# RWKV mixer in a diffusion trunk: last scores ahead of the first opening product, packing ahead of the root, the tail of the inverses on two engines, the second corner inside the scan

## The chip, the cores and the metric

The kernel runs on one NeuronCore of a Trainium2 chip, as one launch. The metric is the device time of one execution in microseconds; lower is better. Engines are named as in the profile: PE (TensorE, with PEld for its weight loads), DVE (VectorE), ACT (ScalarE), POOL (GpSimd) and SP (SyncE, which issues DMAs).

## What is computed

A two-layer backbone over 256 latent tokens and 256 context tokens of width 2048. Layer 0 projects the normalised tokens once, runs differential attention on one half of the columns and a bidirectional RWKV-7 mixer on the other, projects back and applies a squared-ReLU MLP; layer 1 is a Conformer convolution and an MLP. All is float32. The change lies in the RWKV mixer, whose core in the reference is a recurrence over tokens, in each of two directions, for 16 heads of 64 columns:

```python
def step(S, inp):
    w_t, k_t, v_t, kk_t, a_t = inp[:5]
    S = (S * w_t[:, :, None, :]
         - jnp.einsum('bhvk,bhk->bhv', S, kk_t)[..., None] * (kk_t * a_t)[:, :, None, :]
         + v_t[..., None] * k_t[:, :, None, :])
    return S, (jnp.einsum('bhvk,bhk->bhv', S, inp[5]) if emit else None)
```

Afterwards each head's output is centred, divided by its deviation, scaled, given a bonus term and multiplied by a gate (`rwkv7_readout`).

## The kernel before, in words

The program is one stream of instructions per engine, ordered by hand; engines meet through counting semaphores (`wait_ge` on one, `then_inc` on the other). Stages follow each other; the mixer (functions `rwkv_pool`, `rwkv_act`, `rwkv_dve`, `rwkv_pe`) stands between attention and the output projection. It makes eight passes (`HEADS = 8`), each for two heads in both directions, so four instances (`inst`; direction `d = inst // 2`, half `h = inst % 2`). On ACT, DVE and PE the passes are written out one after the other (`body`); only POOL, which loads the next pass's inputs once values, decay products and key products of the last are made (semaphores `v`, `z_ps`, `a_ps`), loops.

Tokens are cut into four chunks of 128 (two of context, two latent), and the recurrence over a chunk becomes matrix work. A pass has two parts.

*Inverse.* For each chunk `c`, PE makes four score products (`scores`, L1607 and L1608) in PSUM banks given by `SCB`, and waits only where a bank's older scores are not yet masked; DVE masks them into SBUF (`mask_scores`, L1335 for context, L1332 for latent chunks). Then 16 triangular 128x128 matrices are inverted, in two groups `b` (context, latent). Each is handled as two 64x64 diagonal blocks and a corner. ACT packs a group's diagonal blocks (`packed`, L1049, two instructions of 64x512); PE opens an accumulation with an identity product (`opened`, L1617). Then come `NS = 12` steps `k`, alternating between the groups, two for each of six levels: DVE masks the group's sum (`masked(k)`, L1346 at level 0, L1349 later) and transposes it (L1352); PE adds the update (`update(k)`, L1649); ACT copies the sums (`level_values`, L1062). So `masked(k)` waits for `update(k - 2)`. For the last level PE does the transposing (`turn_last`, L1660) and ACT the copy (`last_turned`, L1067). Beside these, PE makes two corner products (`corners`, L1635) right behind the first update, and between the steps DVE and PE finish the last pass's readout: variance (L1709), reciprocals of the deviation (`group_scale`, L1375, at k = 1), normalising, affine, bonus and gate (gate products L1715 and L1716 on PE behind update 1), and start on the next pass's keys and queries.

The inverse's tail: ACT copies the inverted blocks into the matrix `tt` (`own_blocks`, L1074, two instructions for each group); PE multiplies for the corner (`corner_half`, L1672) and turns blocks (`corner_turn`, L1684), for group 0 and then 1; ACT and DVE copy the results out (`half_product`, L1081; `turned_blocks`, L1357); `corner` (L1697), on PE inside the scan's first step, makes the corners, and ACT and DVE each copy one half of them (`corner_out`, L1086 and L1362).

*Scan.* Four steps, one a chunk. PE makes right-hand sides (L1759, L1786), ACT copies them (L1110), PE multiplies with `tt` (L1807, the solve), DVE adds (L1464), PE makes the state (L1818, L1819), DVE scales it (L1474, L1477). In the gaps the next pass's inputs are made: rates, decays, key norm, decay sums, and on DVE the value shift (`shift_value`, three instructions, L1228 to L1236) and the decayed keys (`decayed_keys`, L1277 and L1279).

The readout's deviation is on ACT at the start of the next pass (`deviation`): a square (L1040), then a root (L1042), which needs another activation table; the load shows as ACT_TABLE_LOAD. The order of PE around the change was:

```python
scores(x, c, first)
if c == 2 and not first:
    variance(x.last())
if c == 2:
    opened(x, 0)
```

so the scores of chunk 3 stand behind the first opening product, which waits for `packed(x, 0)` on ACT, which stands behind `deviation`.

Of the kernel before, what the change touches and what calls it, by code (L numbers as in the profile page):

```python
# [24 lines left out]
HEADS = 8  # L25
# [210 lines left out]
def build_trunk(nc, a, out):  # L236
    with ExitStack() as top:
# [759 lines left out]
        def rwkv_act(act, steps, attention):  # L997
# [39 lines left out]
            def deviation(x):  # L1037

                act.wait_ge(W["om"], x.n(1, 1))
                nc.scalar.activation(rw["t12"][:, 0, 0:SEQ], rw["o"][:, :], ACT.Square).then_inc(W["sqo"], 1)  # L1040
                act.wait_ge(W["epi_ps"], x.n(3, 3))
                nc.scalar.activation(rw["t12"][:, 0, SEQ:TOK], ps[:, EPI, SEQ:TOK], ACT.Sqrt, scale=1.0 / HD, bias=epsc[:, 1:2]).then_inc(W["sqo"], 1)  # L1042
# [26 lines left out]
            def own_blocks(x, b):  # L1069

                act.wait_ge(W["z_lev"], x.n(NS, NS - 1 + b))
                for e in range(2):
                    h = own_half(e)
                    ins = nc.scalar.activation(rw["tt"][h, 2 * b:2 * b + 2, :, h].rearrange("p c i s -> p i c s"),  # L1074
                                               ps[h, ZB[b], :].rearrange("p (i c s) -> p i c s", c=2, s=HB), ACT.Copy)
                ins.then_inc(W["zz"], 1)
# [6 lines left out]
            def corner_out(x, b):  # L1083

                act.wait_ge(W["off_ps"], x.n(8, 7 + b))
                nc.scalar.activation(rw["tt"][own_half(1), 2 * b:2 * b + 2, 2:4, late_half(1)].rearrange("p c i s -> p i c s"),  # L1086
                                     ps[own_half(1), GB[b], 0:4 * HB].rearrange("p (i c s) -> p i c s", c=2, s=HB), ACT.Copy).then_inc(W["off_a"], 1)

            def inverse(x):

                packed(x, 0)
                packed(x, 1)
                corners(x, 0)
                corners(x, 1)
                for k in range(NT_DVE):
                    level_values(x, k)
                last_turned(x, 0)
                last_turned(x, 1)
                own_blocks(x, 0)
                own_blocks(x, 1)  # L1100
                half_product(x, 0)
                half_product(x, 1)
                corner_out(x, 0)
                corner_out(x, 1)

            def scan(x, last):

                for c in range(4):
                    act.wait_ge(W["rh_ps"], x.n(4, c + 1))
                    nc.scalar.activation(rw["rh"][:, :, :].rearrange("p (d h) s -> p h d s", d=2),  # L1110
                                         ps[:, 0:2, 0:2 * HD].rearrange("p h (d s) -> p h d s", d=2),
                                         ACT.Copy).then_inc(W["rh"], 1)
                    if c == 0:
                        if not last:
                            rates(x.next())
                    elif c == 1:
                        if not last:
                            decays(x.next())
                            key_norm(x.next())
                    elif c == 2:  # L1120
                        if not last:
# [7 lines left out]
            def body(x, first, last):  # L1129
                if not first:  # L1130
# [17 lines left out]
            body(Pass(0, HEADS - 1), False, True)  # L1148
            deviation(Pass(0, HEADS - 1))
# [61 lines left out]
        def rwkv_dve(dve, steps, attention):  # L1211
# [141 lines left out]

            def turned_blocks(x, b):

                dve.wait_ge(W["off_ps"], x.n(8, 4 + 2 * b))
                V.tensor_copy(rw["zt"][:, b, :, :], ps[:, MB[b], 0:4 * HB].rearrange("p (j s) -> p j s", s=HB)).then_inc(W["off_d"], 1)  # L1357

            def corner_out(x, b):

                dve.wait_ge(W["off_ps"], x.n(8, 7 + b))
# [46 lines left out]
            def inverse(x, first, last):  # L1408
# [5 lines left out]
                masked(x, 0)  # L1414
                mask_scores(x, 3)
                for k in range(1, NS):
# [31 lines left out]
                if not last:  # L1448
                    shift_key(x.next(), 2)
                    shift_query(x.next(), 2)  # L1450
                turned_blocks(x, 0)
                turned_blocks(x, 1)
                corner_out(x, 0)
                corner_out(x, 1)
                if not last:
                    dve.wait_ge(W["bv"], x.n(1, 1))
                    for part in range(3):
                        shift_value(x.next(), part)

            def scan(x, last):  # L1460

                for c in range(4):
# [16 lines left out]
                    dve.wait_ge(W["sp"], x.n(3, c + 1))  # L1479
                    if c == 0 and not last:  # L1480
                        decayed_keys(x.next())
# [58 lines left out]
        def rwkv_pe(pe, attention):  # L1540
# [123 lines left out]
            def corner_half(x, b):  # L1664

                pe.wait_ge(W["zz"], x.n(NS + 2, NS + 1 + b))
                for h in range(2):
# [20 lines left out]
            def corner(x, b):  # L1688

                pe.wait_ge(W["off_a"], x.n(6, 3 + b))  # L1690
                pe.wait_ge(W["off_d"], x.n(4, 1 + b))
# [32 lines left out]
            def inverse(x, first):  # L1724

                for c in range(4):
# [5 lines left out]
                    if c == 2:  # L1732
                        opened(x, 0)
# [17 lines left out]
                for b in range(2):  # L1751
                    corner_half(x, b)
                    corner_turn(x, b)
# [21 lines left out]
            def scan(x, last):  # L1775
# [5 lines left out]
                for c in range(4):  # L1781
# [21 lines left out]
                    if c % 2 == 0:  # L1803
                        pe.wait_ge(W["off_a"], x.n(6, 5 + c // 2))
                        pe.wait_ge(W["off_d"], x.n(4, 3 + c // 2))
# [19 lines left out]
                    if c == 0:  # L1825
                        if not last:
# [1124 lines left out]
```

## Time and profile before

| | us |
|---|---|
| median of 3 runs | 3269.04 (3264.67 to 3271.74) |
| profiled execution, its own time | 3263.43 |
| its span, first to last instruction | 3261.8 |
| busy in the span: PE / PEld / DVE / ACT / POOL | 3021.5 / 2491.8 / 2191.4 / 1253.5 / 216.6 |
| mean granted TensorE clock | 0.970 of full speed |

The page of the profile lists these sums for the whole kernel, most of which is dense matrix products outside the mixer. Of PE's share of the chain that ended last, the line of those products (L445) has 46% of the span. For the mixer one has to ask for stretches of time: the stage runs from about 744 to 1286 us. In a timeline each row is a run of like instructions: its start, its length, engine and line, what it writes and reads, their number, and in brackets how long the engine stood idle before and which instruction released it. PEclk is the granted clock as a share of 2.4 GHz; 0.5 is the lower of two levels, 1.2 GHz.

### The profile page before, as it was taken

The numbers are of one execution on the slowest core, as the hardware profiler recorded it, in microseconds if no ns is written. First come the engines' busy times: TensorE is split into PE (matmuls) and PEld (weight loads), VectorE is DVE, ScalarE is ACT, GpSimd is POOL, SyncE is SP. The second block draws the span as 40 slices with busy tenths as digits, with TensorE's granted clock in tenths as the row PEclk, the third lists the DMA queues.
The fourth block names the chain that finished last, engine by engine and source line by source line (L and its number), as shares of the span: only waits on it lengthen the run. The fifth ranks groups of instructions, "written<-read, shape, count | busy, mean of one in ns | idle before, by whom it ended". The sixth has DMA issues, their size and how long they took to land.

```text
span 3261.8 us, 49969 instructions
## 1 busy us (share of the span) xinstructions
PE 3021.5 (93%) x20896; PEld 2491.8 (76%) x20896; DVE 2191.4 (67%) x2720; ACT 1253.5 (38%) x1446; POOL 216.6 (7%) x394
## 2 busy tenths in 40 slices
PE   4999999787888887999999999999889899999999
PEld 2588987446667766788888888799867788888887
DVE  2687766477777775578787787759974555555554
ACT  1322221264444443434344444334543433434342
POOL 1000000001000100012212121100000000000000
PEclk8799999899999998999999999999989999999999
DMA  9976987790000031668888887755305556555553
GB/s 332 354 273 231 324 289 243 277 343 22 12 14 13 22 67 50 225 228 284 291 291 288 278 302 274 264 167 183 104 6 178 167 192 193 187 187 194 193 181 129
DMA packets 306012, 640.58 MB, mean 196 GB/s; under 512 B 19035, under 2 KB 23937, under 8 KB 303585
## 3 DMA queue, kind: packets, MB, share of 16 engines
q1 hardware_dynamic: 269280, 529.94, 48.0%
q0 software_dynamic: 28384, 94.76, 8.9%
q10 hardware_dynamic: 8128, 12.72, 1.1%
q8 instruction: 166, 2.72, 0.3%
q14 instruction: 54, 0.44, 0.0%
HBM read 623.81 MB, written 13.40 MB: 195 GB/s over the span
## 4 chain that ended last, share of the span: by engine, by line
PE 82%; DVE 9%; DMA 4%; ACT 3%; issue 1%; ACTq 0%; SPq 0%; POOLq 0%; DVEq 0%
PE ps L445 46%; PE ps L463 15%; PE ps L465 7%; DMA raw<-in_ada_w_dram 3%; PE ps L2371 2%; DVE rw_mb L1349 1%; DVE rw_mt L1352 1%; PE ps L382 1%; PE ps L1807 1%; PE ps L1759 1%; PE ps L1607 1%; PE ps L1608 1%; ACT rw_tt L1074 1%; DVE rw_scl L1332 1%; PE ps L1649 1%
## 5 line engine op out<-in xcount | busy, mean ns | idle before, releaser
L422 DVE TENSOR_TENSOR split_lo<-raw,split_hi 128x2048 fp32r<-128x2048 f32 (+1 forms) x372 | 849.8, 2286 | 495.2 <-ACT split_hi L410 487.7
L410 ACT ACTIVATE split_hi<-raw 128x2048 fp32r<-128x2048 f32 x368 | 702.2, 1912 | 1175.4 <-PE ps L445 837.2
L463 PE MATMUL ps<-xa,split_hi 128*128 128x512 f32 x2048 | 720.6, 397 | 6.7 <-ACT xa L617 6.7
L465 PE MATMUL ps<-xa,split_lo 128*128 128x256 f32 x2048 | 573.6, 280 | 0.0
L463 PEld LDWEIGHTS ps<-xa,split_hi 128*128 128x128 f32 x2048 | 384.3, 188 | 100.8 <-ACT xa L617 7.7
L445 PE MATMUL ps<-split_hi,hT_hi 128*128 128x512 f32 x1024 | 399.5, 390 | 0.0
L445 PE MATMUL ps<-split_hi,hT_lo 128*128 128x512 f32 x1024 | 398.4, 389 | 0.0
L445 PE MATMUL ps<-split_lo,hT_hi 128*128 128x512 f32 x1024 | 398.4, 389 | 0.0
L465 PEld LDWEIGHTS ps<-xa,split_lo 128*128 128x128 f32 x2048 | 386.6, 189 | 0.2
L445 PEld LDWEIGHTS ps<-split_hi,hT_hi 128*128 128x128 f32 x1024 | 192.2, 188 | 41.6 <-issue 1.8
L445 PEld LDWEIGHTS ps<-split_hi,hT_lo 128*128 128x128 f32 x1024 | 192.3, 188 | 40.1
L445 PEld LDWEIGHTS ps<-split_lo,hT_hi 128*128 128x128 f32 x1024 | 192.2, 188 | 39.3
L445 PE MATMUL ps<-xa,split_hi 128*128 128x256 f32 x1024 | 184.7, 283 | 3.8 <-ACT xa L617 3.8
L445 PE MATMUL ps<-split_hi,xa 128*128 128x512 f32 x512 | 162.5, 397 | 18.2 <-ACT xa L2096 11.7
L1936 DVE SCALAR_TENSOR_TENSOR line<-line,cvec 128x512 f32<-128x512 f32 x160 | 119.9, 750 | 70.7 <-DMA line<-in_ada_w_dram 65.0
L445 PEld LDWEIGHTS ps<-xa,split_hi 128*128 128x128 f32 x1024 | 159.7, 192 | 4.3 <-ACT xa L617 4.3
L445 PE MATMUL ps<-mx_hi,split_hi 128*128 128x512 f32 (+1 forms) x448 | 158.6, 354 | 0.0
L445 PE MATMUL ps<-mx_hi,split_lo 128*128 128x512 f32 (+1 forms) x448 | 157.4, 351 | 0.0
L445 PE MATMUL ps<-mx_lo,split_hi 128*128 128x512 f32 (+1 forms) x448 | 157.4, 351 | 0.0
L445 PE MATMUL ps<-xa,split_lo 128*128 128x256 f32 x512 | 144.9, 283 | 0.0
L382 PE MATMUL ps<-raw,s 128*32 128x512 f32 x512 | 86.3, 770 | 62.5 <-DMA raw<-in_ada_w_dram 57.4
L752 DVE SCALAR_TENSOR_TENSOR line<-gate,s,line 128x512 f32<-128x512 f32 x161 | 120.8, 750 | 27.9 <-DMA gate<-in_ada_w_dram 15.8
(385 smaller groups left out, 4489.6 us busy)
## 6 DMA issues: line engine op xcount, KB each, us to landing
raw<-in_mlp_w_dram SPq DMA_DIRECT2D x256, 1024.0 KB, 5.4
raw<-in_ada_w_dram SPq DMA_DIRECT2D x64, 1024.0 KB, 9.6
raw<-in_mix_in_w_dram SPq DMA_DIRECT2D x48, 1024.0 KB, 5.5
raw<-in_conv_pw_w_dram SPq DMA_DIRECT2D x48, 1024.0 KB, 5.4
gate<-in_ada_w_dram SPq DMA_DIRECT2D x172, 256.0 KB, 5.0
line<-in_ada_w_dram POOLq DMA_DIRECT2D x171, 256.0 KB, 5.1
late<-in_ada_w_dram POOLq DMA_DIRECT2D x85, 256.0 KB, 5.1
tmpa<-in_ada_w_dram SPq DMA_DIRECT2D x84, 256.0 KB, 4.8
```

Source lines behind the costliest of these rows:

```text
L382: mm = pe.matmul(ps[32 * kk:32 * kk + 32, ADA_ACC[acc], :], s32[:, c * CHUNK + kk, :], raw[:, c, kk, :], start=(c == 0), stop=(c == NCH - 1))
L410: nc.scalar.activation(split_hi[:, c, :, 0:n], raw[:, c, :, 0:n], ACT.Copy).then_inc(hi_done, 1)
L422: nc.vector.tensor_tensor(split_lo[:, c, :, 0:n], raw[:, c, :, 0:n], split_hi[:, c, :, 0:n], ALU.subtract).then_inc(lo_done, 1)
L445: mm = pe.matmul(dst, l, r, start=(first and i == 0 and opens), stop=(last and i == 2), skip_group_check=True)
L463: pe.matmul(ps[:, base + j, :], split_hi[:, c, kk, j * P:(j + 1) * P], both, start=(k == 0), stop=False, skip_group_check=True)
L465: mm = pe.matmul(ps[:, base + j, 0:SEQ], split_lo[:, c, kk, j * P:(j + 1) * P], xa_hi[:, k, :], start=False, stop=(k == KT - 1), skip_grou ...
L752: nc.vector.scalar_tensor_tensor(out=acc, in0=piece[n % M_BUF], scalar=scale, in1=acc, op0=ALU.mult, op1=ALU.add).then_inc(macc_ok, 1)
L1074: ins = nc.scalar.activation(rw["tt"][h, 2 * b:2 * b + 2, :, h].rearrange("p c i s -> p i c s"), ps[h, ZB[b], :].rearrange("p (i c s) -> p ...
L1332: ins = V.tensor_tensor(rw["scl"][:, c - 2, inst, :].rearrange("p (q t) -> p q t", q=4), ps[:, SCB[n], :].rearrange("p (q t) -> p q t", q= ...
L1349: V.tensor_tensor(out, ps[:, ZB[b], :].rearrange("p (d j s) -> p d j s", d=2, s=HB), m, ALU.mult).then_inc(W["mb"], 1)
L1936: nc.vector.scalar_tensor_tensor(out=acc, in0=lpiece[n % L_BUF], scalar=scale, in1=acc, op0=ALU.mult, op1=ALU.add).then_inc(macc_ok, 1)
L2371: mm = pe.matmul(ps[:, j // 2, (j % 2) * SEQ:(j % 2 + 1) * SEQ], diag[:, t % DIAG_SLOTS, j, :], gpad[:, KT - PE_F + j, t:t + SEQ], start=( ...
```

## The change

On PE, `opened(x, 0)` moves behind all four groups of scores; `corner_turn(x, 1)` and `corner(x, 1)` move into the scan. On ACT the deviation is split in square and root, with `packed(x, 0)` between them; each `last_turned` moves next to its level's copy; `own_blocks` keeps one half and `corner_out` moves into the scan. DVE gets the other half of `own_blocks`, masks all scores before level 0, and does `corner_out(x, 1)`, the value shift and the decayed keys in other places of the scan. No DMA is added or moved.

```diff
 ACT
-            def deviation(x):
+            def deviation_squares(x):
 
                 act.wait_ge(W["om"], x.n(1, 1))
                 nc.scalar.activation(rw["t12"][:, 0, 0:SEQ], rw["o"][:, :], ACT.Square).then_inc(W["sqo"], 1)
+            def deviation(x):
+
                 act.wait_ge(W["epi_ps"], x.n(3, 3))
...
             def own_blocks(x, b):
 
                 act.wait_ge(W["z_lev"], x.n(NS, NS - 1 + b))
-                for e in range(2):
-                    h = own_half(e)
-                    ins = nc.scalar.activation(...)
-                ins.then_inc(W["zz"], 1)
+                h = own_half(0)
+                nc.scalar.activation(...).then_inc(W["zz"], 1)
...
             def inverse(x):
 
-                packed(x, 0)
                 packed(x, 1)
                 corners(x, 0)
                 corners(x, 1)
                 for k in range(NT_DVE):
                     level_values(x, k)
-                last_turned(x, 0)
-                last_turned(x, 1)
+                    if k >= NT_DVE - 2:
+                        last_turned(x, k - (NT_DVE - 2))
                 own_blocks(x, 0)
                 own_blocks(x, 1)
                 half_product(x, 0)
                 half_product(x, 1)
-                corner_out(x, 0)
-                corner_out(x, 1)
... scan, behind the copy of the right-hand side
                     if c == 0:
+                        corner_out(x, 0)
                         if not last:
                             rates(x.next())
+                        corner_out(x, 1)
... body
                 if not first:
+                    deviation_squares(x.last())
+                packed(x, 0)
+                if not first:
                     deviation(x.last())
                 inverse(x)
 DVE
+            def own_blocks(x, b):
+
+                dve.wait_ge(W["z_lev"], x.n(NS, NS - 1 + b))
+                h = own_half(1)
+                V.tensor_copy(rw["tt"][h, 2 * b:2 * b + 2, :, h].rearrange("p c i s -> p i c s"),
+                              ps[h, ZB[b], :].rearrange("p (i c s) -> p i c s", c=2, s=HB)).then_inc(W["off_d"], 1)
... inverse
-                masked(x, 0)
                 mask_scores(x, 3)
-                for k in range(1, NS):
+                for k in range(NS):
                     masked(x, k)
...
                     shift_query(x.next(), 2)
+                own_blocks(x, 0)
+                own_blocks(x, 1)
                 turned_blocks(x, 0)
+                corner_out(x, 0)
                 turned_blocks(x, 1)
-                corner_out(x, 0)
-                corner_out(x, 1)
-                if not last:
-                    dve.wait_ge(W["bv"], x.n(1, 1))
-                    for part in range(3):
-                        shift_value(x.next(), part)
... scan, behind the state
+                    if c == 0:
+                        corner_out(x, 1)
                     if c == 0 and not last:
+                        dve.wait_ge(W["bv"], x.n(1, 1))
+                        for part in range(3):
+                            shift_value(x.next(), part)
+                    if c == 1 and not last:
                         decayed_keys(x.next())
 PE
             def corner_half(x, b):
 
                 pe.wait_ge(W["zz"], x.n(NS + 2, NS + 1 + b))
+                pe.wait_ge(W["off_d"], x.n(6, 1 + b))
... inverse
                     if c == 2 and not first:
                         variance(x.last())
-                    if c == 2:
-                        opened(x, 0)
+                opened(x, 0)
                 update(x, 0)
...
-                for b in range(2):
-                    corner_half(x, b)
-                    corner_turn(x, b)
+                corner_half(x, 0)
+                corner_turn(x, 0)
+                corner_half(x, 1)
... scan
                     if c == 0:
                         corner(x, 0)
-                        corner(x, 1)
+                        corner_turn(x, 1)
... behind the state and outputs of the step
                     if c == 0:
+                        corner(x, 1)
                         if not last:
                             decays(x.next(), 0)
```

The counts of the semaphores `off_ps` and `off_d` in the waits are adapted to the new orders.

## Rows read from the trace of the kernel before

**Rows 1.** Busy time by stretch, the fourth pass: us, engines PE to POOL, PEclk, DMA share.
```profile
945.00:1012.00 67.00, 57.24 (x909) 46.02 (x909) 49.66 (x100) 30.15 (x55) 4.77 (x8) 0.97 0.05 15
```

**Rows 2.** Timeline of PE, third pass: start, us, line, op, count [idle before <-releaser].
```profile
886.98 1.12 PE L1617 MATMUL ps<-rw_zz,ident_t 128*128 128x512 f32 x2 [1.72 <-ACT rw_zz L1049]
...
890.07 0.97 PE L1649 MATMUL ps<-rw_zz,rw_mt 64*64 64x64 f32 x26
...
893.04 1.12 PE L1617 MATMUL ps<-rw_zz,ident_t 128*128 128x512 f32 x2 [1.07 <-ACT rw_zz L1049]
...
895.59 0.70 PE L1715 MATMUL ps<-rw_sg,rw_gup 128*128 128x256 f32 x2
...
897.45 1.15 PE L1649 MATMUL ps<-rw_zz,rw_mt 64*64 64x64 f32 x32 [0.54 <-DVE rw_mt L1352]
```

**Rows 3.** Timeline of DVE, third pass.
```profile
884.03 2.48 DVE L1332 TENSOR_TENSOR rw_scl<-ps,rw_smask 128x512 f32<-128x512 f32 x4
...
893.02 0.69 DVE L1346 TENSOR_TENSOR rw_mb<-rw_zz,rw_lmask 128x512 f32<-128x512 f32 x1 [1.33 <-ACT rw_zz L1049]
...
893.75 0.71 DVE L1352 STREAM_TRANSPOSE rw_mt<-rw_mb 128x512 f32<-128x512 f32 x1
...
894.38 1.73 DVE L1375 RECIPROCAL rw_t<-rw_t 128x128 f32<-128x128 f32 x2
...
897.62 0.68 DVE L1349 TENSOR_TENSOR rw_mb<-ps,rw_lmask 128x512 f32<-128x512 f32 x1
...
899.26 0.68 DVE L1349 TENSOR_TENSOR rw_mb<-ps,rw_lmask 128x512 f32<-128x512 f32 x1
```

**Rows 4.** Timeline of ACT, third pass.
```profile
883.26 1.28 ACT L1042 ACT_TABLE_LOAD   x1
...
885.30 0.47 ACT L1042 ACTIVATE rw_t<-ps,epsc 128x256 f32<-128x256 f32 x1 [0.76 <-PE ps L1709]
...
885.67 1.25 ACT L1049 ACTIVATE rw_zz<-rw_scc 64x512 f32<-64x512 f32 x2
```

**Rows 5.** Busy time by stretch, the last scores of the fourth pass.
```profile
953.20:958.00 4.80, 4.78 (x20) 3.07 (x20) 2.79 (x5) 0.00 (x0) 0.00 (x0) 0.64 0.00 0
```

**Rows 6.** Timelines of PE and of DVE, fourth pass.
```profile
953.22 1.13 PE L1617 MATMUL ps<-rw_zz,ident_t 128*128 128x512 f32 x2 [1.72 <-ACT rw_zz L1049]
...
960.52 0.69 DVE L1346 TENSOR_TENSOR rw_mb<-rw_zz,rw_lmask 128x512 f32<-128x512 f32 x1 [1.33 <-ACT rw_zz L1049]
```

**Rows 7.** List of waits in the mixer: total us, times, longest.
```profile
POOL rw_rkv L942 <- PE ps L1556: 187.9, 6, 44.8
...
PE ps L1672 <- ACT rw_tt L1074: 4.8, 16, 0.4
```

**Rows 8.** Timeline of DVE, first pass.
```profile
758.60 2.44 DVE L1332 TENSOR_TENSOR rw_scl<-ps,rw_smask 128x512 f32<-128x512 f32 x4
...
765.07 0.69 DVE L1349 TENSOR_TENSOR rw_mb<-ps,rw_lmask 128x512 f32<-128x512 f32 x1
```

**Rows 9.** Timelines of PE and of ACT, the fourth pass's tail of the inverse.
```profile
980.88 2.08 PE L1649 MATMUL ps<-rw_zz,rw_mt 64*64 64x64 f32 x64
...
982.07 2.41 ACT L1074 ACTIVATE rw_tt<-ps 64x512 f32<-64x512 f32 x4 [0.44 <-PE ps L1649]
```

**Rows 10.** Timeline of DVE, third pass's scan.
```profile
920.52 0.68 DVE L1228 TENSOR_TENSOR rw_kd<-rw_rkv 128x512 f32<-128x512 f32 x1
...
922.42 0.42 DVE L1464 TENSOR_TENSOR rw_ru<-ps,rw_ru 128x256 f32<-128x256 f32 x1
...
924.42 0.81 DVE L1277 TENSOR_SCALAR rw_kd<-rw_a,rw_cur 128x1024 f32<-128x1024 f32 x1
...
925.27 1.23 DVE L1279 TENSOR_TENSOR rw_kd<-rw_kd,rw_k 128x1024 f32<-128x1024 f32 x1
...
932.34 0.42 DVE L1464 TENSOR_TENSOR rw_ru<-ps,rw_ru 128x256 f32<-128x256 f32 x1 [2.56 <-PE ps L1807]
```

**Rows 11.** Timeline of PE, last pass's scan.
```profile
1254.95 1.10 PE L1807 MATMUL ps<-rw_ru,rw_tt 128*128 128x64 f32 x8 [0.89 <-ACT rw_ru L1110]
```

More of the change, by code:

```diff
@@ L1071, in own_blocks @@
                 act.wait_ge(W["z_lev"], x.n(NS, NS - 1 + b))
-                for e in range(2):
-                    h = own_half(e)
-                    ins = nc.scalar.activation(rw["tt"][h, 2 * b:2 * b + 2, :, h].rearrange("p c i s -> p i c s"),
-                                               ps[h, ZB[b], :].rearrange("p (i c s) -> p i c s", c=2, s=HB), ACT.Copy)
-                ins.then_inc(W["zz"], 1)
+                h = own_half(0)
+                nc.scalar.activation(rw["tt"][h, 2 * b:2 * b + 2, :, h].rearrange("p c i s -> p i c s"),
+                                     ps[h, ZB[b], :].rearrange("p (i c s) -> p i c s", c=2, s=HB), ACT.Copy).then_inc(W["zz"], 1)
             def half_product(x, b):
@@ L1083, in corner_out @@
             def corner_out(x, b):
-                act.wait_ge(W["off_ps"], x.n(8, 7 + b))
+                act.wait_ge(W["off_ps"], x.n(8, 6 + 2 * b))
                 nc.scalar.activation(rw["tt"][own_half(1), 2 * b:2 * b + 2, 2:4, late_half(1)].rearrange("p c i s -> p i c s"),
@@ L1148, in rwkv_act @@
             body(Pass(0, HEADS - 1), False, True)
+            deviation_squares(Pass(0, HEADS - 1))
             deviation(Pass(0, HEADS - 1))
@@ L1352, in masked @@
                     V.transpose(rw["mt"][:, b, :, :].rearrange("p j s -> p (j s)"), rw["mb"][:, b, :, :].rearrange("p j s -> p (j s)")).then_inc(W["mt_d"], 1)
+            def own_blocks(x, b):
[3 more added lines that the diff above has]
+                              ps[h, ZB[b], :].rearrange("p (i c s) -> p i c s", c=2, s=HB)).then_inc(W["off_d"], 1)
             def turned_blocks(x, b):
-                dve.wait_ge(W["off_ps"], x.n(8, 4 + 2 * b))
+                dve.wait_ge(W["off_ps"], x.n(8, 4 + 3 * b))
                 V.tensor_copy(rw["zt"][:, b, :, :], ps[:, MB[b], 0:4 * HB].rearrange("p (j s) -> p j s", s=HB)).then_inc(W["off_d"], 1)
             def corner_out(x, b):
-                dve.wait_ge(W["off_ps"], x.n(8, 7 + b))
+                dve.wait_ge(W["off_ps"], x.n(8, 6 + 2 * b))
                 V.tensor_copy(rw["tt"][own_half(0), 2 * b:2 * b + 2, 0:2, late_half(0)].rearrange("p c i s -> p i c s"),
@@ L1690, in corner @@
                 pe.wait_ge(W["off_a"], x.n(6, 3 + b))
-                pe.wait_ge(W["off_d"], x.n(4, 1 + b))
+                pe.wait_ge(W["off_d"], x.n(6, 3 + 2 * b))
                 for h in range(2):
@@ L1804, in scan @@
                         pe.wait_ge(W["off_a"], x.n(6, 5 + c // 2))
-                        pe.wait_ge(W["off_d"], x.n(4, 3 + c // 2))
+                        pe.wait_ge(W["off_d"], x.n(6, 4 + c))
                     for inst in range(4):
```

## The prediction

> **What bounds it now.** The change touches one stage, the RWKV mixer, which runs as eight passes (one per pair of heads) between about 744 and 1286 us. I read the mean granted clock first, then the busy times by pass. In the fourth pass no engine is full: PE 57.2, DVE 49.7, ACT 30.2 of 67 us, DMA 5%, POOL 4.8 [rows 1]. So the pass is a chain that hops between engines, and what counts is the waits on it. The timelines of the third pass show where. On PE, the first opening product (L1617, 886.98) sits 1.72 us behind ACT's packing, and the last group of score products stands behind it on PE; the second opening product waits again, 1.07 us, for the second packing [rows 2]. On DVE, the first level (L1346) is done before the last score masks, and the second starts 1.33 us late at 893.02 [rows 3]. On ACT, the reason is order: table load, a 0.76 us wait for the variance, the root, and only then the packing at 885.67, though the scores that it packs were masked when the third mask group began, at 884.03 [rows 4, 3]. The last view is the list of waits: at the inverse's tail PE stands 0.3 us on average, twice a pass, for ACT's copies of the own blocks [rows 7].
>
> **Front of the inverse (passes 2 to 8).** PE is free at 886.98 - 1.72 = 885.26; opening product and last scores take 890.07 - 886.98 = 3.09 us together [rows 2]. In the new order they run without a wait, scores first, to 888.35. The banks of those scores are free in time: they need masks up to the tenth score, done about 1.3 us after 884.03. ACT packs from 884.15 to 885.4 (1.25), then table load 1.28 and root 0.47 end at 887.2 [rows 4]; nobody asks for the root before DVE's reciprocals.
> DVE: the third mask group starts at 884.03 and the fourth follows directly; at 2.44 each, the better price of a group, they end at 888.9 [rows 3, 8]. Level 0 (0.69 + 0.71) ends at 890.25; meanwhile ACT's second packing (1.25) ends at 890.2, so level 1 runs at once, to 891.65, reciprocals 1.65 to 893.3, then DVE's own pace (about 1.6 a level: 897.62 to 899.26) would bring the level of k=4 at 896.5 instead of 899.26 [rows 3].
> PE: the opening product is over at 888.35, so PE now stands 1.9 us for level 0: this is the wait that takes the old one's place, and corners, second opening product and update 1 are queued behind it. From 890.28: first update and corners 893.04 - 1.07 - 890.07 = 1.9, opening product 1.1, update 1 about 1.1, gate products 897.45 - 0.54 - 895.59 = 1.32, update 2 1.15 [rows 2], end 896.8. So PE, not DVE, releases k=4, at 896.85. Gain 2.4 us per pass; bounds 1.5 (every product of that PE run pays a small gap) and 2.8 (DVE's pace). Seven passes: **16.8**.
>
> **The clock.** In the third pass the granted clock stays at 1.00. In the fourth it is 0.64 on average over 953.2 to 958.0, right after the same 1.72 us wait [rows 5], so about 3.5 of 4.8 us ran at 1.2 instead of 2.4 GHz. The second pass and the sixth and seventh show 0.97 as the fourth does [rows 1], the third and fifth 1.00, and the eighth falls only in its scan: four falls behind seven such waits. It costs 1.26: from first opening product to second level 960.52 - 953.22 = 7.30 [rows 6], against 893.02 - 886.98 = 6.04 [rows 2, 3]. That wait goes: 4 x 1.26 = **5.0** back. But the new wait ahead of update 0 is a little longer (1.9), so I expect falls there at least as often: five of the seven, and the first pass. There the price is up to half of 3.5 us, 1.7, since PE is the path behind it; down to 0 if the stretch lies in the wait. I take 1.5: 6 x 1.5 = **9.0** lost (bounds 0 and 8 x 1.7 = 13.6).
> The Trainium skill ("TensorE: Matmul & The Clock Gate", Part 1) warns of a clock that falls back only for idle gaps longer than any wait of this stage. The trace disagrees: four of seven waits of 1.72 us were followed by a fall [rows 5]. By the page there would be no new falls, and the sum would be 27.6 instead of 18.6.
>
> **First pass.** It has no root, no reciprocals and no gate products. Its last masks ended at 758.60 + 2.44 = 761.04, behind level 0; without that they end 1.35 earlier, at 759.7, level 0 is over at 761.1, and PE's 1.9 + 1.1 + 1.1 bring update 1's end to 765.2, where DVE's k=3 started at 765.07 before [rows 8, 2]. So nothing is gained, and some tenths are lost: **-0.3** (bounds 0 and -0.8).
>
> **Tail of the inverse.** ACT copied four quarter blocks in 2.41 us from 982.07 on [rows 9]. Now each engine copies two. ACT's take 0.60; DVE's kind is not in the trace: 0.60 as on ACT, or 0.68 as its masked level on twice the partitions [rows 9, 3]; I take 0.68, as the same engine's. Then block 0 is ready at 982.75, before PE ends its two updates at 982.96 [rows 9], and block 1 while PE turns block 0. Both waits go: 16 of them, 4.8 us in all [rows 7], so **4.8** (bounds 2.4 and 4.8). DVE is free for it only if its query shift is over by 982.05; cover gone would cost what it is late. The added wait on PE has nothing else late behind it. The turned block 1 and corner 1 change places, so PE's work up to the second step of the scan is the same. ACT's last turned block moves ahead of the last level's copy: PE runs the second turning product then, so 0.
>
> **Scan.** DVE: the value shift (920.52 to 922.42, 1.9) leaves its place ahead of the first sum; the second corner (0.42, as the sum of as many columns at 922.42) and that shift take the decayed keys' place (0.81 + 1.23), 0.3 longer, while PE's corner product, about 0.5, makes everything there later by as much. The decayed keys fit the 2.56 us before the third sum [rows 10]; without that cover each pass would pay up to 2.0. ACT's second corner waits behind the sigmoids, ahead of the next right-hand side, which PE delivers later than that corner. POOL's queue: its input loads wait for values and decay products; the latter came last [rows 7] and still do to some tenths; no DMA is added. So 0 (bounds -0.5 and +0.3 a pass).
> In the last pass nothing fills PE: it stood 0.89 us ahead of the first solve because ACT took the corners before the right-hand side [rows 11]. That order is turned: 0.9; and the corner product falls into the wait for the state: 0.4. Together **1.3** (bounds 0 and 1.5).
>
> **Sum.** 16.8 + 5.0 - 9.0 - 0.3 + 4.8 + 1.3 = 18.6 us. What follows the mixer starts when its last rows are ready, so I let it all come through. The profiled execution took 3263.4 us: 3244.8. The three timed runs have their median at 3269.0, 5.6 above it, and I forecast in their terms: 3250.4, **3250**. With every term at its good bound the gain is 33 us (3236), with every one at its bad bound about 0 (3269).
>
> **Rivals.**
> A: no new fall. For it: three of seven old waits passed without one. Against: the new wait is longer. The 9.0 stay: 3241. The page's rule named above would give this end too.
> B: the gain is given back in the levels. If the low clock lasts for two such stretches per pass, 7 us, half of it, 3.5, is lost eight times: 16.8 + 5.0 - 0.3 + 6.1 - 28 = -0.4, **3269**. The same end comes if the masks do not close up on DVE and the PE run decides as in the first pass. For: PE's update chain then has little slack. Against: in the fourth pass the clock was back within 4.8 us [rows 5].
> C: slower. The place is the same wait ahead of update 0: the clock stays low for the levels too, since there PE only answers DVE. Half the low time is lost where PE is the path, so with the 27.6 us of other gains spread over eight passes, 3.45 each, it decides from 7 us low per pass. At 10 us: 8 x 5 - 27.6 = +12.4, **3281**. Against: the levels ran at full clock before with waits of 0.3 to 0.5 on PE (0.54 at 897.45 [rows 2]).
>
> **Chances.** Forecast 0.60, A 0.20, B 0.13, C 0.07. About 0.2%, 6.5 us, is what a measurement of this kernel can tell from no change, so faster means below 3262.5: forecast and A, and the better edge of B: 0.82; same 0.11; slower 0.07. The range takes in A down to the good bounds, and leaves out most of B and C: **3236 to 3262**.
>
> **What would show it.** Right: in passes 2 to 8 no wait ahead of the first opening product, a wait near 1.9 us ahead of update 0 for DVE's level 0, the root behind the packing, L1349 of k=4 about 2.4 us earlier from the pass's scores, no wait of L1672, a pass of about 64 us. Wrong: a PE wait ahead of the last scores; the tail's copies on DVE starting late behind the query shift; a third sum on DVE late behind decayed keys; granted clock below 0.97 in the passes.

## The result and the profile after

The changed kernel takes 3245.74 us (median of 5 runs, 3242.09 to 3248.36) against 3266.20 for the kernel before (5 runs): a ratio of 0.9938, 95% interval [0.9924, 0.9952], 20.5 us. Faster by more than 0.2%, and within the range. The forecast was 3250, 18.6 us below the 3269.04 of the first three runs. The profiled execution took 3245.74, its span is 3244.1 (3261.8 before).

To compare passes I take the time from the first score product of one to that of the next; the whole mixer goes from the first score product of pass 1 to the first activation of the next stage.

| us | pass 1 | 2 | 3 | 4 | 5 | 6 | 7 | 8 | mixer |
|---|---|---|---|---|---|---|---|---|---|
| before | 62.35 | 67.19 | 66.24 | 67.51 | 66.24 | 67.55 | 67.42 | 71.08 | 535.58 |
| after | 61.96 | 63.37 | 64.66 | 64.68 | 64.69 | 65.02 | 64.86 | 65.80 | 515.04 |

The mixer gained 20.54 us, close to the change of the median, 20.46; the spans differ by 17.7 only because the mixer starts 1.6 us later in this profile and what follows it took 1.2 us more.

Timeline of PE in the third pass, after (start, length, line, operation, count, idle before):

```profile
881.98 0.70 PE L1723 MATMUL ps<-rw_t,rw_blk 128*128 128x256 f32 x2
882.60 0.71 PE L1620 MATMUL ps<-rw_kx,rw_bh 64*128 64x256 f32 x4
...
884.63 1.12 PE L1630 MATMUL ps<-rw_zz,ident_t 128*128 128x512 f32 x2
887.71 1.60 PE L1662 MATMUL ps<-rw_zz,rw_mt 64*64 64x64 f32 x26 [1.95 <-DVE rw_mt L1356]
...
889.39 1.58 PE L1648 MATMUL ps<-rw_bh,rw_kx 64*64 64x64 f32 x29
890.90 1.26 PE L1630 MATMUL ps<-rw_zz,ident_t 128*128 128x512 f32 x2
892.09 1.15 PE L1662 MATMUL ps<-rw_zz,rw_mt 64*64 64x64 f32 x32
```

The variance (L1723), the last scores and the opening product (L1630) run without a wait, where before stood 1.72 us [rows 2]. The wait is now 1.95 us, ahead of the first update (L1662), and that update takes 1.60 us for the 26 products that took 0.97 [rows 2]: PE is at its lower clock there, and for the 29 corner products (1.58). Timelines of ACT and DVE of the same stretch:

```profile
881.56 1.27 ACT L1052 ACTIVATE rw_zz<-rw_scc 64x512 f32<-64x512 f32 x2 [0.91 <-DVE rw_scc L1339]
882.85 1.28 ACT L1045 ACT_TABLE_LOAD   x1
884.14 0.47 ACT L1045 ACTIVATE rw_t<-ps,epsc 128x256 f32<-128x256 f32 x1
```

```profile
881.44 4.87 DVE L1336 TENSOR_TENSOR rw_scl<-ps,rw_smask 128x512 f32<-128x512 f32 x8
886.22 0.68 DVE L1350 TENSOR_TENSOR rw_mb<-rw_zz,rw_lmask 128x512 f32<-128x512 f32 x1
...
887.64 0.69 DVE L1350 TENSOR_TENSOR rw_mb<-rw_zz,rw_lmask 128x512 f32<-128x512 f32 x1
...
895.62 0.69 DVE L1353 TENSOR_TENSOR rw_mb<-ps,rw_lmask 128x512 f32<-128x512 f32 x1 [0.60 <-PE ps L1662]
```

ACT packs first, then loads the table and takes the root [rows 4]. DVE masks the eight latent scores in one run of 4.87 us, and the two groups' level 0 follows directly, without the 1.33 us of before [rows 3]. But the level of k=4 now waits 0.60 us for PE; it starts, at 895.62, 17.91 us after the pass's first score, against 18.97 before (899.26 less 880.29). The clock by pass, passes 1 to 4 (busy times, then PEclk, DMA share, GB/s):

```profile
752.40:814.30 61.90, 54.02 (x907) 45.65 (x906) 48.38 (x94) 27.71 (x51) 3.86 (x6) 0.98 0.05 15
814.30:877.70 63.40, 55.72 (x912) 45.86 (x912) 51.43 (x101) 29.39 (x53) 4.94 (x8) 1.00 0.05 16
877.70:942.40 64.70, 57.04 (x914) 47.19 (x914) 51.54 (x101) 29.38 (x53) 4.96 (x8) 0.97 0.05 15
942.40:1007.00 64.60, 57.00 (x912) 47.03 (x912) 51.53 (x101) 29.47 (x53) 4.95 (x8) 0.97 0.05 15
```

Pass 2 runs at 1.00, passes 3 to 7 at 0.97 (pass 8 adds the low clock of its scan); pass 1 shows 0.98 because its first scores still run at the lower clock that the stage ahead left. Within pass 3:

```profile
877.71:884.60 6.89, 6.89 (x66) 5.54 (x66) 6.15 (x15) 3.42 (x5) 0.00 (x0) 1.00 0.01 2
884.63:887.70 3.07, 1.13 (x3) 0.30 (x2) 3.04 (x6) 1.26 (x2) 0.00 (x0) 1.00 0.00 0
887.71:892.10 4.39, 4.39 (x67) 3.51 (x68) 4.32 (x7) 1.27 (x3) 0.00 (x0) 0.61 0.00 0
892.10:910.00 17.90, 14.97 (x387) 13.05 (x387) 15.79 (x36) 5.96 (x11) 1.09 (x2) 1.00 0.03 8
```

The low clock lies in the 4.4 us behind the wait, and nowhere else. The tail of the inverse on PE, DVE and ACT, third pass:

```profile
909.67 2.06 PE L1662 MATMUL ps<-rw_zz,rw_mt 64*64 64x64 f32 x64
911.68 0.51 PE L1686 MATMUL ps<-rw_tt,rw_ru 64*64 64x64 f32 x10
...
912.61 0.68 PE L1686 MATMUL ps<-rw_tt,rw_ru 64*64 64x64 f32 x16
```

```profile
910.84 0.69 DVE L1362 COPY rw_tt<-ps 64x512 f32<-64x512 f32 x1 [0.17 <-PE ps L1662]
911.77 0.69 DVE L1362 COPY rw_tt<-ps 64x512 f32<-64x512 f32 x1 [0.24 <-PE ps L1662]
...
923.31 0.42 DVE L1471 TENSOR_TENSOR rw_ru<-ps,rw_ru 128x256 f32<-128x256 f32 x1 [1.21 <-PE ps L1820]
...
926.50 1.23 DVE L1283 TENSOR_TENSOR rw_kd<-rw_kd,rw_k 128x1024 f32<-128x1024 f32 x1
928.10 0.42 DVE L1471 TENSOR_TENSOR rw_ru<-ps,rw_ru 128x256 f32<-128x256 f32 x1 [0.38 <-PE ps L1820]
```

```profile
910.84 0.59 ACT L1076 ACTIVATE rw_tt<-ps 64x512 f32<-64x512 f32 x1 [0.34 <-PE ps L1662]
911.77 0.59 ACT L1076 ACTIVATE rw_tt<-ps 64x512 f32<-64x512 f32 x1 [0.34 <-PE ps L1662]
```

Each engine copies one half of the blocks, and `corner_half` (L1686) starts when the updates end, without the waits of the 16 rows before [rows 7]. The last three rows of DVE are the scan: the third sum (L1471, 928.10) follows the decayed keys with 0.38 us of cover left of the 2.56 before [rows 10]. The end of the last pass on PE:

```profile
1238.58 1.08 PE L1820 MATMUL ps<-rw_ru,rw_tt 128*128 128x64 f32 x8
...
1246.42 0.66 PE L1799 MATMUL ps<-rw_sp,rw_kx 64*128 64x64 f32 x8 [0.84 <-DVE rw_sp L1484]
...
1249.50 0.42 PE L1831 MATMUL ps<-rw_vt,rw_kht 128*64 128x64 f32 x4
...
1253.29 0.66 PE L1799 MATMUL ps<-rw_sp,rw_kx 64*128 64x64 f32 x8
```

The first solve no longer waits 0.89 us [rows 11].

### The profile page after: what moved, and what is told of

It is laid out like the page before. It is cut to its first block, busy times and chain, and to the rows that moved or that the text cites. A ratio compares the mean times of both kernels' runs of the same rounds, so it can differ in the third digit from the quotient of the medians.

```text
span 3244.1 us, 49985 instructions
## 1 busy us (share of the span) xinstructions
PE 3021.5 (93%) x20896; PEld 2496.8 (77%) x20896; DVE 2202.5 (68%) x2736; ACT 1244.9 (38%) x1430; POOL 217.1 (7%) x394
## 4 chain that ended last, share of the span: by engine, by line
PE 83%; DVE 9%; DMA 4%; issue 2%; ACT 2%; ACTq 0%; SPq 0%; POOLq 0%; DVEq 0%
PE ps L445 46%; PE ps L463 15%; PE ps L465 7%; DMA raw<-in_ada_w_dram 3%; PE ps L2385 2%; PE ps L1662 2%; DVE rw_scl L1336 1%; DVE rw_mb L1353 1%; PE ps L382 1%; PE ps L1820 1%; PE ps L1772 1%; DVE rw_mt L1356 1%; DVE rw_scc L1339 1%; PE ps L1569 1%; DVE line L752 1%
## 5 line engine op out<-in xcount | busy, mean ns | idle before, releaser
L1662 PEld LDWEIGHTS ps<-rw_zz,rw_mt 64*64 64x64 f32 x3072 | 100.3, 138 | 56.5 <-DVE rw_mt L1356 53.4
```

What stands on the lines that cost most here:

```text
L1662: mm = pe.matmul(ps[own_half(e), ZB[b], j * HB:(j + 1) * HB], R["mt"][own_half(e), b, j, :], R["zz"][own_half(e), b, j, :], start=False, s ...
```

## The experiments

A pass "at full clock" is one whose PEclk is 1.00; a "fall" is a stretch of a pass at the lower clock. All ratios are against the kernel before, run on the same chip; the first four experiments share a chip, the next three another, and the repeats and the last a third, so medians of different groups are compared with care.

**Which part pays.** Four kernels take the change apart. First, on the kernel before, only the place of the packing on ACT:

```diff
+                    deviation_squares(x.last())
+                packed(x, 0)
+                if not first:
                     deviation(x.last())
                 inverse(x)
...
-                packed(x, 0)
                 packed(x, 1)
```

> The kernel before with one edit: ACT packs group 0 between the square and the root. Theory (the change's gain in the front is a mixture, and the packing's place is most of it): the first opening product waits some 0.2 us instead of 1.72, the second packing and level 1 come about 1.35 us earlier in seven passes, and the clock no longer falls behind the first opening product: 7 x 1.35 + 4 x 1.2 = about 14 us less than before, 3252 for a before of 3266. Rival (the order of PE and DVE carries the gain, as the forecast's sum has it): the last scores still stand behind the opening product, so no more than the wait itself is saved where PE is the path: below 5 us.

Second, the whole front on the kernel before (the edit above, `opened(x, 0)` behind all scores on PE, all masks ahead of level 0 on DVE):

> The kernel before with the whole front of the change (packing ahead of the root, last scores ahead of the first opening product, all masks ahead of level 0) and the old tail and scan. Theory: 2.3 us in seven passes, the four old clock falls (1.2 each) gone, six new ones (1.37 each) behind the wait ahead of update 0: 16.1 + 4.7 - 8.2 = 12.6 us less than before, no better than the packing alone. Rival: the front is worth its full 2.3 + old falls, 20 us, and the tail nothing.

Third, the kernel after with the front put back in its old order on all three engines, so tail and scan alone:

```diff
-                packed(x, 0)
-                if not first:
                     deviation(x.last())
+                packed(x, 0)
...
+                masked(x, 0)
                 mask_scores(x, 3)
-                for k in range(NS):
+                for k in range(1, NS):
...
-                opened(x, 0)
+                    if c == 2:
+                        opened(x, 0)
```

> The changed kernel with the front as before: only the tail of the inverse and the scan are changed. Theory: 0.6 us of waits at the tail in eight passes and 1.3 us in the last pass's scan, 6 us less than before (up to 8.5 if the last scan's clock also stays up longer, as in the changed kernel's profile). Rival: the corner product that moved behind the state costs its 0.5 us a pass and the tail's waits come back as DVE's copies: 0 to 2 us.

Fourth, the kernel after with only the two orders of PE and DVE put back (the last two hunks above):

> The changed kernel with the orders of PE and DVE at the front as before (first opening product ahead of the last scores, level 0 ahead of the last masks); packing ahead of the root, tail and scan stay. Theory: the sum of packing alone and tail, 14 + 6 = 20 us less than before, as good as the changed kernel (20.5), because the reorder's further 1 us a pass is paid back in clock falls behind its new wait. Rival: without the reorder 7 x 2.3 are lost, so it is 10 us or more slower than the changed kernel.

| kernel | median us | ratio | pass, us | mixer, us |
|---|---|---|---|---|
| packing's place alone | 3251.55 | 0.9949 [0.9936, 0.9963] | 64.77, no fall | 518.98 |
| whole front | 3252.34 | 0.9950 [0.9937, 0.9964] | 65.2, fall in passes 1 to 7 | 523.03 |
| tail and scan alone | 3257.50 | 0.9967 [0.9955, 0.9979] | 65.7, four falls | 528.94 |
| after, old orders on PE and DVE | 3244.68 | 0.9927 [0.9913, 0.9940] | 64.23, no fall | 514.24 |

Tail and scan are worth 6.6 us of the mixer (535.58 less 528.94), where my terms gave 4.8 + 1.3. The front is worth 12.55; 16.8 + 5.0 - 9.0 - 0.3 gave 12.5. But a mixer time is that of one execution: the last pass alone took 65.80 us in this profile of the kernel after and 62.14 in a second one. By the medians the front is worth 16.6 us, tail and scan 11.4, each within 4 or so either way, so neither agreement is as close as it looks. Passes 1 to 7, without that last scan, are steadier (449.2 and 450.0 in those two profiles). They took 464.5 us before, 450.3 with the packing's place alone, 454.5 with the whole front, 459.5 with tail and scan alone, 449.2 after and 447.3 with the old orders on PE and DVE. In them the place of the packing alone is worth 14.2 us, more than the 10.0 of the front with the two new orders; by the medians the two are level. The rival of the first experiment, below 5 us, is out. Timeline of PE with the packing's place alone, fourth pass:

```profile
952.13 1.13 PE L1623 MATMUL ps<-rw_zz,ident_t 128*128 128x512 f32 x2 [0.21 <-ACT rw_zz L1052]
953.18 0.71 PE L1613 MATMUL ps<-rw_kx,rw_bh 64*128 64x256 f32 x4
...
955.21 0.97 PE L1655 MATMUL ps<-rw_zz,rw_mt 64*64 64x64 f32 x26
...
958.23 1.12 PE L1623 MATMUL ps<-rw_zz,ident_t 128*128 128x512 f32 x2 [1.12 <-ACT rw_zz L1052]
```

The opening product still stands ahead of the last scores, but waits only 0.21 us; the update (L1655) stands behind scores that keep PE busy while DVE makes level 0, and the clock stays. The second wait stays too, 1.12 us, and this is what the new orders save and the fall eats. By the medians the new orders are worth nothing, 3244.68 without and 3245.74 with; by passes 1 to 7 they cost 1.9 us.

**Is it the wait, or what comes earlier?** If the corner products, which need nothing of DVE's level, stood ahead of update 0, they would fill half of the wait:

```diff
                 opened(x, 0)
-                update(x, 0)
                 corners(x, 0)
                 corners(x, 1)
+                update(x, 0)
                 opened(x, 1)
```

> The changed kernel with the two groups of corner products moved ahead of the first update, into the wait for level 0. Theory (a wait of 1.95 us makes the clock fall, one of 1.07 does not, and PE is the path behind it): the wait shrinks to about 1.05, none of the six falls behind it remains (6 x 1.37 = 8.2), and PE's run to update 2 is 0.9 shorter, of which DVE's pace leaves 0.35 (0.9 in the first pass): 8.2 + 7 x 0.35 + 0.9 = about 11 us less than the changed kernel, 31 less than before. Rival (the falls have another cause, such as the small products): only the path's 3.4 us.

It took 3235.59 us, ratio 0.9899 [0.9884, 0.9914]; the mixer 504.70, 30.9 less than before. Timeline of PE:

```profile
1009.45 1.12 PE L1630 MATMUL ps<-rw_zz,ident_t 128*128 128x512 f32 x2
1010.50 0.97 PE L1648 MATMUL ps<-rw_bh,rw_kx 64*64 64x64 f32 x32
1012.52 1.15 PE L1662 MATMUL ps<-rw_zz,rw_mt 64*64 64x64 f32 x32 [1.04 <-DVE rw_mt L1356]
```

The wait is 1.04; passes 2 to 7 run at 1.00 and take 62.9 to 63.1 (64.7 to 65.0 after, where they have a fall). This beats both kernels. But in it the corners are also earlier. So one kernel fills the wait with work that helps nobody: the corner products are made twice, into the same banks, and only the second ones are told to ACT (`False` leaves the signal out).

```diff
                 opened(x, 0)
+                corners(x, 0, False)
+                corners(x, 1, False)
                 update(x, 0)
                 corners(x, 0)
                 corners(x, 1)
```

> The changed kernel, in which the corner products are made once more, into the same places, inside the wait ahead of the first update; the rest is untouched, so nothing that the path waits for comes earlier. Theory: only the clock changes: the products end 1 us before level 0 is ready, the falls go, 6 x 1.37 = 8 us less than the changed kernel although PE does more. Rival (the cause is not the wait): no gain, or a loss of some tenths a pass.

It took 3240.05 us, ratio 0.9913 [0.9900, 0.9927], with 32 more products a pass than the kernel after:

```profile
1015.67 0.97 PE L1648 MATMUL ps<-rw_bh,rw_kx 64*64 64x64 f32 x32
1017.69 0.97 PE L1663 MATMUL ps<-rw_zz,rw_mt 64*64 64x64 f32 x26 [1.04 <-DVE rw_mt L1356]
...
1018.67 0.92 PE L1648 MATMUL ps<-rw_bh,rw_kx 64*64 64x64 f32 x29
```

The update behind the wait takes 0.97 again, and passes 2 to 6 take 63.2 instead of 64.7. Passes 1 to 7 took 442.2 us, 7 less than after. The median is 5.7 us below that of the kernel after, where 8 were expected, and the intervals of the two ratios overlap, so it is the passes that show it. The fall is what costs, and keeping PE at work avoids it; the corners' earlier place adds a quarter of a us a pass (63.17 to 62.92).

**Filling the wait whole.** The gate products also need nothing of the levels:

```diff
                 corners(x, 0)
                 corners(x, 1)
+                if not first:
+                    gates(x.last())
                 update(x, 0)
...
-                    if k == 1 and not first:
-                        gates(x.last())
-                    elif k == 8:
+                    if k == 8:
```

> As the kernel with the corners in the wait, and the two gate products there too (they only need the root). Theory: PE does not wait at all ahead of the first update (the update starts 0.2 us later than DVE would allow, hidden behind the reciprocals), no falls, DVE is the path: the same 31 us below before, within 2. Rival (a wait of 1.05 us still lets the clock fall in some passes): this one is 3 us or more faster than the one with the corners alone. Second rival (PE's later update 0 delays the levels): slower by up to 0.2 us a pass.

No wait is left ahead of update 0 in passes 2 to 8, and passes 2 to 6 take 62.9 to 63.0, as with the corners alone: what was a wait is now work, and the pass is no shorter. But it took 3240.18, ratio 0.9910 [0.9897, 0.9924], no better than the corners alone, and in its profiled execution pass 7 took 79.3. So it was run again, beside three others.

> The kernel with corners and gate products in the wait, again. Open is whether its median, 4.6 us above that of the corners alone, was one disturbed pass (a granted clock near 0.5 for some 35 us in pass 7 of the profiled execution) or belongs to it. Theory (passes are equal, 62.92 in both): within 2 us of the corners alone. Rival (the PE run without a wait brings long low stretches): again 4 us or more behind, with a pass well above 63 us.

> The kernel with the corners in the wait, again. Theory: 10 us less than the changed kernel on the same chip, passes of 62.9 us at full clock.

> The changed kernel again, on one chip with the three below, so that they can be set against each other. Theory: about 20 us less than before, six of seven passes with a clock fall behind the wait ahead of the first update.

> The changed kernel with the front orders of PE and DVE as before, again. Theory (the reorder's gain is paid back in clock falls): within 4 us of the changed kernel on the same chip, either way; passes of 64.2 us at full clock against 63.4 without and 64.7 with a fall. Rival: clearly slower, by 8 us or more.

| again | median us | ratio |
|---|---|---|
| corners and gates | 3243.32 | 0.9932 [0.9918, 0.9946] |
| corners alone | 3237.64 | 0.9907 [0.9893, 0.9922] |
| after | 3243.72 | 0.9929 [0.9916, 0.9942] |
| after, old orders on PE and DVE | 3244.16 | 0.9928 [0.9915, 0.9941] |

The last two agree once more: the new orders pay nothing as they stand. On one chip the corners alone are 6.1 us ahead of the kernel after, not the 10 that the first timings on two chips suggested (8.2 us by passes 1 to 7, 441.8 against 450.0). Corners and gates stay 5.7 us behind the corners alone, as the rival said, and pass 7 has most of it: 69.29 against 64.38. But its reason, a run of PE without a wait, is not what the trace shows. PE and POOL there, corners and gates:

```profile
1164.46 0.24 PE L1686 MATMUL ps<-rw_tt,rw_ru 64*64 64x64 f32 x1
1168.13 0.50 PE L1686 MATMUL ps<-rw_tt,rw_ru 64*64 64x64 f32 x10 [3.43 <-issue]
...
1169.74 1.97 PE L1772 MATMUL ps<-rw_vt,rw_scc 128*128 128x64 f32 x8
```

```profile
1159.45 0.89 POOL L664 DMA_DIRECT2D gate<-mod_scratch  x1 [8.88 <-DMA gate<-mod_scratch]
1168.39 0.89 POOL L664 DMA_DIRECT2D gate<-mod_scratch  x1 [8.05 <-DMA gate<-mod_scratch]
```

PE stands 3.43 us behind one corner product, with no wait that the profile shows ("issue"), then runs at half clock (1.97 us for products of 1.10). POOL is loading gate rows for a later stage in this pass, four accumulating transfers (DMAs that add to what lies at their target), and PE goes on as one of them ends (the next issue is at 1168.39). In the first profile of this kernel PE stood 2.61 us at the same line, to 1166.07, and POOL's next issue was at 1167.38; in the second one of the corners alone it stood 1.57 us, to 1164.52, and POOL's next issue was at 1164.58.

To tell place and transfer apart, the transfers were moved into pass 8:

```diff
+            load_gate_up(Pass(0, HEADS - 1))
             gate_bias(pool, 0, 2)
             for g in range(4):
                 gate_part(pool, 0, 0, 2, g)
-            load_gate_up(Pass(0, HEADS - 1))
```

> Edit: the kernel with corners and gate products ahead of the first update (3240.18 and 3243.32 us in its two timings), with one thing moved on POOL: the last pass's load of the gate's up-matrix ahead of the five transfers that fill the row of gates for a later stage (the bias row and four accumulating transfers, 8.5 us each). That load waits for the last pass's gate products, so the five transfers move from the seventh pass into the eighth. Question: what holds PE in the seventh pass, 1.6 to 3.4 us ahead of the corner products, with no wait that the profile shows. Theory: the accumulating transfers, beside which the stall was seen each time. Then the seventh pass shows no stall and no low clock and takes 62.9 us as passes 2 to 6 do; against the 69.3 and 79.3 us of its two profiles that is 6 us and more, and the time comes to that of the corners alone or better, 3234 to 3238 us, unless the stall moves into the eighth pass with the transfers (then 3240 to 3243 and a gap of issue there). Rival: the stall belongs to the place in the program (the instructions of that pass and how they are fetched) and not to the transfers; then the seventh pass shows it again, ahead of the corner products or nearby, with no transfer of POOL running, and the time stays at 3240 to 3243.

Pass 7 took 62.92, with no stall and PEclk 1.00. Now pass 8 has a stall of 0.90 us, in the middle of a solve. PE and POOL there:

```profile
1231.62 0.33 PE L1820 MATMUL ps<-rw_ru,rw_tt 128*128 128x64 f32 x2 [0.90 <-issue]
...
1236.55 1.97 PE L1820 MATMUL ps<-rw_ru,rw_tt 128*128 128x64 f32 x8 [0.48 <-ACT rw_ru L1108]
```

```profile
1221.89 0.90 POOL L664 DMA_DIRECT2D gate<-mod_scratch  x1 [8.50 <-DMA gate<-mod_scratch]
1231.08 0.88 POOL L664 DMA_DIRECT2D gate<-mod_scratch  x1 [8.28 <-DMA gate<-mod_scratch]
```

Again PE goes on near the end of a transfer (POOL's next issue is 0.54 us earlier). Behind it the next solve runs at half clock (1.97 us), and pass 8 takes 68.45 where the second run of corners and gates had 63.23; but every kernel here has some low clock in that scan, so not all of this is the stall's. The time, 3237.60 (ratio 0.9906 [0.9889, 0.9922]), is that of the corners alone, though 3240 to 3243 was given for a stall that moves; its profiled execution, the one with this stall, took 3243.20, the longest of its four. So the stall goes with the transfers. Yet they are not enough: nine other profiles have them in pass 7 and show no such stall, and one (corners twice) shows only 0.34 us.

The rival's place in the program has its part too. The profile lists loads of instructions as a DMA queue of their own (q8): 166 loads of 16 KB, one for every 257 of the 42641 instructions that the trace has of PE. In all three profiles with a long stall in pass 7, PE stops ahead of one and the same instruction, and the stall that moved stands 2048 recorded instructions, 8 x 256, behind that place. Queues and their packets in the second run of corners and gates, from 1164.70 to 1165.90, when PE already stood, and from there to 1166.88:

```profile
q0 software_dynamic: 31, 0.25, 101.6%
```

```profile
q0 software_dynamic: 20, 0.06, 31.3%
q8 instruction: 1, 0.02, 6.0%
```

The software queue (q0), which carries POOL's transfers, is busy throughout, and the load of instructions comes only at 1165.92 to 1166.87; PE goes on 1.26 us later. In the other two it goes on 1.11 and 1.46 us behind the landing of such a load, at the stall in pass 8 1.40 us, at that of 0.34 us 1.48 us. With the transfers moved, the load for the place in pass 7 landed at 1160.92, 2.6 us ahead of PE, which passed there at 1163.52 without a stop. So PE seems to run out of instructions where the next load of them comes late beside a transfer. This is read from five traces; no run changed the loads, and what delays them was not tried.

## Why the prediction held, step by step

**Front, 16.8.** Without falls a pass went from 66.24 to 63.37, 2.87, of which the tail has 0.55; 2.3 are left for the front, against 2.4. The order that I gave, PE and not DVE releasing k=4, is what the trace shows: a 0.60 us wait for PE at 895.62.

**New falls, -9.0.** Six, as forecast, at 64.68 less 63.37 = 1.3 each, 8 us in sum, against 1.5 each. But I had put five in passes 2 to 8 and one in the first. In fact the first two passes have none, though their waits are 2.62 and 1.94 us, and passes 3 to 8 all have one behind 1.95. A second profile of the same kernel has the same six, none in pass 2, and one more in the first pass behind 2.74; with the whole front alone passes 1 to 7 have one and the eighth none. So the length of this wait alone doesn't decide it; why some were spared stays open, and that the count came out at six is in part luck. Rival A (no new fall, 3241) is refuted as a forecast of this kernel, and is nearly the time of the kernel that fills the wait with useless work, 3240.05. The Trainium skill ("TensorE: Matmul & The Clock Gate", Part 1) has a rule by which only longer idle gaps cost clock, and that rule misses these six falls behind 1.95 us; the same part also tells of a clock that swings where PE idles briefly but often.

**Old falls, 5.0.** The passes with a fall took 0.95 to 1.3 more than 66.24, 4.7 in sum, and those falls are gone.

**First pass, -0.3.** It gained 0.4, with about 0.55 from the tail, so its front lost some 0.15; in the second profile it had a fall and took 62.84, a loss of 0.5. The wait ahead of update 0 is 2.62, longer than the 1.9 that I reckoned with. The other kernels' first passes vary by over 1 us, so nothing finer can be read.

**Tail, 4.8.** All 16 waits are gone. DVE's copy of a half block took 0.69 us, as taken from the masked level (0.68); ACT's 0.59.

**Scan, 0 and 1.3.** In the third pass the first of DVE's four sums comes 1.15 us sooner behind the last update than before, and the other three 0.44 to 0.51 sooner, which is the tail's gain: the scan itself gains and loses nothing, as forecast. The last pass gained 5.28, though: its own terms give 2.3 - 1.3 + 0.55 + 1.3 = 2.85. The other 2.4 I put down to the clock: before, PE ran from about 1265 on at the lower clock to the end of the pass, after it did so from 1249.5 to about 1253 and from about 1256.5 on. Busy time and clock of PE from the end of the inverse on, before and after:

```profile
1250.00:1286.33 36.33, 28.20 (x288) 21.77 (x283) 10.16 (x26) 4.86 (x13) 0.00 (x0) 0.71 0.00 1
```

```profile
1235.00:1267.42 32.42, 25.85 (x287) 19.85 (x282) 10.65 (x27) 4.33 (x11) 0.00 (x0) 0.78 0.00 1
```

PEclk is 0.71 before and 0.78 after: 0.29 x 36.33 = 10.5 us of clock withheld against 0.22 x 32.42 = 7.1, so 3.4 is the most that this can give. I had no term for it, and it varies from one execution to the next: in the second profile of the kernel after the last pass took 62.14, with PEclk at 0.94 from 1236.00 to its end. The sum with measured sizes is 16.1 (seven fronts of 2.3) + 4.7 - 8 - 0.15 + 4.4 (eight tails of 0.55) + 1.3 + 2.4 = 20.7, against 20.54 in the table. But 1.3 is still my estimate and 2.4 is what was left of the last pass, so the two together are no check; and that 18.6 came within 2 us is luck in that the last pass made up for what front and tail fell short. Rival B's fall that lasts through two stretches and C's through the levels were not seen: the low clock lies between 887.7 and about 891.

What I missed is the question which of the parts pays. I priced the front as one step. Its first half, the packing ahead of the root, gives 14.2 us alone in passes 1 to 7 (17.4 by the medians); the reorder on PE and DVE saves the second wait and makes the longer one, and with the fall its sum is nil by the medians and a loss of 1.9 and 3.4 us in passes 1 to 7 of the two pairs of profiles. I had both numbers in the sum (1.07 saved, 1.5 lost) but did not set them against each other.

## What to carry to other kernels

Price each half of a reorder by itself: here moving ACT's short instructions ahead of its table load gave all of the front's gain, and the reorder of two other engines none. Where a reorder leaves PE idle ahead of a product that it must wait for, fill the wait with work that is ready (the corner products: 3237.64 against 3243.72 on one chip); even useless work pays by the clock alone, 7 us in passes 1 to 7. After moving a stage in time, look for what it now runs beside, such as a transfer for a later stage.

## What the runs showed of the hardware

- In the front of the inverse, waits of PE of 1.94 to 1.95 us were followed by the lower clock in 18 of 21 passes (two profiles of the kernel after, one of the whole front alone, passes 2 to 8), waits of 1.72 in 8 of 14 (before, and tail and scan alone). Where 1.04 or 1.12 was the longest wait (corners first, corners twice, packing alone, old orders on PE and DVE), none of 42 passes had a fall in its front. A fall cost 1.0 to 1.3 us.
- The first pass does not follow its longer wait as surely: behind 2.62 us it had no fall, behind 2.74 and 2.75 it had one, and behind 1.84 in five of six kernels or repeats. In the last scan of the kernel after the clock fell at 1249.50 with no wait above 0.84 near it.
- 32 useless products a pass made passes 2 to 6 shorter than without them: 63.2 us against 64.7.
- PE stood up to 3.43 us with no wait that the profile shows, beside an accumulating transfer of POOL, and went on 1.1 to 1.5 us after a load of its instructions had landed; the clock fell behind three of the four stalls, not behind that of 1.57 us.
- One and the same order of instructions gave pass 7 as 62.92 and 64.38 (corners alone) and as 69.29 and 79.3 (corners and gates): the stall decides, and with it a part of the spread between runs.
